# Attention of a two-layer decoder trunk: the order in which it takes its four tiles of queries is turned round

## The chip, the cores and the metric

One core of a Trainium2 chip runs the whole computation as one program. The metric is the device time in microseconds (us), as the median of several runs. Beside it stands one execution recorded by the hardware profiler, from which all rows below are taken.

## The reference, cut to what matters

The reference is a decoder trunk of two layers over 512 positions of 1024 features. Each layer is a mixer, a layer norm, a mixture of 32 experts (the top two of one group for each position), a second norm and a gated addition. The change touches only the core of the second layer's mixer:

```
def block(bi):                                   # 128 queries
    _, idx = lax.top_k(I, topk)                  # the 128 best causal keys of each query
    valid = idx <= tq[None, :, None]
    c_sel = jax.vmap(lambda c, i: c[i])(c_kv, idx)
    q_abs = jnp.einsum('bqhd,chd->bqhc', qh, w_uk)
    logits = jnp.einsum('bqhc,bqkc->bqhk', q_abs, c_sel) * scale
    logits = logits - slopes[None, None, :, None] * dist[:, :, None, :]
    prob = jax.nn.softmax(jnp.where(valid[:, :, None, :], logits, -jnp.inf), axis=-1)
    o = jnp.einsum('bqhc,chd->bqhd', jnp.einsum('bqhk,bqkc->bqhc', prob, c_sel), w_uv)
o = lax.map(block, jnp.arange(T // Q_BLOCK))     # 512 / 128 = 4 blocks
return o @ w_out
```

There are 16 heads of 64. A block of queries looks at no key behind its own last position, so block 0 has at most 128 keys, and block 3 has 512. Nothing passes from one block to another.

## The kernel before, in words

The program is a row of stages. Each is a block in which TensorE (PE), VectorE (DVE), ScalarE (ACT), GpSimd (POOL) and SyncE (SP, which issues most DMAs) have a list of instructions each, tied together by semaphores; between two stages all engines meet. Layer 0's mixer, experts and second norm come first. Then `latents()` (L1833) makes queries (`QH`), keys (`KH`) and values (`VH`) of layer 1 and the masks of the chosen keys (`DMASK`, L2109). Then comes `attention()` (L2127), then `out_projection(1, ...)` (L680, called at L2342), and then the experts of layer 1, whose weights stream in by DMA. The first loads of these weights are issued by SP in the output projection's block (L761, L770, L775), as their buffers are used by attention.

Attention does not gather keys: it makes the scores of all causal keys and masks those that were not chosen. Its work is 64 units, one for each tile `t` of 128 queries and each of the 16 heads `h` (L2130). A unit is `width[t]` = 128 (t + 1) keys wide. The steps of one unit, and the lines that do them:

- TensorE makes the scores in one of four PSUM banks (L2175).
- VectorE adds the mask and the distance penalty, keeps the smallest value (L2218) and writes one of eight buffers `LG`.
- ScalarE takes the exponential and its sum (L2247).
- VectorE takes the reciprocal of the sum (L2224, two units later).
- GpSimd multiplies the probabilities by it (L2271); for every fourth unit VectorE does it (L2229, three units later).
- TensorE transposes the probabilities, a block of 128 keys at a time, `t + 1` of them (L2184, six units later), into one of two PSUM banks.
- ScalarE copies them to SBUF (L2163 by way of L2208's helper, at L2251); for every fourth unit VectorE does it (L2208, seven units later).
- TensorE multiplies them with the values, for two units at once, in `2 (t + 1)` matmuls (L2196, eight units later).

TensorE's list goes two units a round: scores of units i and i + 1, transposes of i - 6 and i - 5, values of i - 8 and i - 7. There are 32 rounds with scores and four behind them without. The engines' lists are written out in the order of the units, so what a unit waits for also holds back what stands behind it. The transpose of unit j waits for the copy of unit j - 2 (L2182), which for j = 3, 7, 11, ... is VectorE's.

When the 16 heads of a tile are done, ScalarE copies the result, a half of the heads at a time, with rounding (`finish_high`, L2150), and VectorE takes the remainder (`finish_low`, L2156). They write the columns of that tile in `MCH` and `MCL`, which the output projection reads after the meeting. Beside all this ScalarE (L2260) and GpSimd (L2275) split the output projection's weights in a high and a low part, one row of 512 in every four units.

The order of the tiles is the tuple `ORDER`. It is read by `units` and by `mixed_of` (L2146), which names the tile that is finished.

Of the kernel before, what the change touches and what calls it, by code (L numbers as in the profile page):

```python
# [25 lines left out]
T = SEQ // P  # L26
# [24 lines left out]
def build(nc, A, out):  # L51
    ctx = ExitStack()
    ctx.enter_context(nc.allow_non_contiguous_dma(reason="small vectors to one feature per partition"))
    with ctx:
# [39 lines left out]
        def three(ap, b):  # L94
            return ap.rearrange("p (a b) -> p a b", b=b)
# [2030 lines left out]

        def attention():  # L2127
            n = "att"
            ORDER = tuple(range(T - 1, -1, -1))
            units = [(t, h) for t in ORDER for h in range(AH)]  # L2130
            N = len(units)
            LAG_R, LAG_D, LAG_T, LAG_V = 2, 3, 6, 8
# [13 lines left out]
            def mixed_of(half, nth):  # L2146
                t = ORDER[nth]
                return [m[:, 4 * half:4 * half + 4, t * P:(t + 1) * P] for m in (MCH, MCL)] + [three(PS[:, 6 + half, :], P)]
# [190 lines left out]
        layer_end(0, next_layer_loads, lambda sp, s_done: None, True)  # L2339
        latents()  # L2340
        attention()
        out_projection(1, second_products, [(s_cwout, 2)], load_first_1, load_half_way_1, load_after_products_1)  # L2342
        layer_end(1, lambda sp, inj: None, store_tiles, False)
# [46 lines left out]
```

How the kernel before makes its waits and increments, by code:

```python
            def wait_full(self, eng, j):  # L132
                eng.wait_ge(self.full, j + 1)
# [1 line left out]
            def wait_emptied(self, eng, j):  # L135
                o = self.owners[j]
                eng.wait_ge(self.emptied[o], self.owners[:j + 1].count(o))
# [10 lines left out]
            def done(self, ins):  # L148
                self.n += 1
                ins.then_inc(self.sem, 1)
                self.eng.wait_ge(self.sem, self.n)
# [5 lines left out]
            def wait(self):  # L157
                self.eng.wait_ge(self.sem, self.n)
# [18 lines left out]
            def act(self, act, t):  # L177
                for u in range(2):
                    act.wait_ge(self.full, 2 * t + u + 1)
                    act.activation(XT[:, 4 * u:4 * u + 4, t * P:(t + 1) * P], three(PS[:, self.bank(t) + u, :], P),
                                   ACT.Copy).then_inc(self.copied, 1)
# [1 line left out]
            def wait(self, eng, t):  # L183
                eng.wait_ge(self.copied, 2 * (t + 1))
# [18 lines left out]
            def dve_tile(self, dve, own, t, first_half=None):  # L203
                own.wait()
                dve.bn_aggr(mv[:, t, :], stats[:, 2 * t:2 * t + 2, :]).then_inc(self.var, 1)
                dve.wait_ge(self.var, t + 1)
                own.mark(dve.scalar_tensor_tensor(X[:, t, :], X[:, t, :], mv[:, t, 0:1], ln_g[:, :],
                                                  ALU.subtract, ALU.mult))
                dve.wait_ge(self.std, t + 1)
                own.done(dve.reciprocal(rstd[:, t:t + 1], rstd[:, 8 + t:9 + t]))
```

## Time and profile before

| what | us |
| --- | --- |
| median of 3 runs | 1601.47 |
| lowest and highest | 1599.45, 1601.72 |
| the profiled execution | 1597.89 |
| its span in the trace | 1596.0 |
| TensorE busy in the span | 1400.3 |
| VectorE, ScalarE, GpSimd busy | 449.6, 360.2, 249.1 |

The span reaches from the first to the last recorded instruction; the execution's own time also has what lies around it. Matmuls are pipelined, so the duration of one (in a timeline, the second number) is longer than the distance from its start to that of the next: what TensorE's work costs is best read from starts. In a timeline, neighbouring instructions of the same line and shape are merged in one row with their count. A 32 bit matmul or transpose of a unit is one or two recorded instructions. Busy time says nothing of who holds up whom; for that the waits are read.

### The profile page before, as it was taken

What the parts mean: (1) busy time and instruction counts of PE and PEld (TensorE: products, weight loads), DVE (VectorE), ACT (ScalarE), POOL (GpSimd) and SP (SyncE); (2) the same over time, 40 slices, a digit from 0 to 9 for tenths busy, and PEclk for the clock granted to TensorE, in tenths of its full rate; (3) what the DMA queues carried; (4) which work ended last, traced back from release to release, by engine and by line L of the source; (5) the groups of instructions that cost most, each with busy time, mean ns of one, the idle gap of its engine ahead of it and who ended that gap; (6) DMA issues with size and microseconds to landing.
All of it is one profiled execution on the core that took longest, in us unless ns stands there. A gap on an engine that the chain in (4) does not pass through costs nothing. (4 is left out here: it accounts for less than half of the span.)

```text
span 1596.0 us, 18000 instructions
## 1 busy us (share of the span) xinstructions
PE 1400.3 (88%) x6504; PEld 735.4 (46%) x6504; DVE 449.6 (28%) x1092; ACT 360.2 (23%) x724; POOL 249.1 (16%) x360
## 2 busy tenths in 40 slices
PE   6998898997787889889899988989987878899897
PEld 5886783332232333336666556843332323333246
DVE  3435361000000101029459453530000000011085
ACT  3224011111110101014546674101110101011141
POOL 0004001211111111110221352012211111111100
PEclk8999989999999999999899999989999999999999
DMA  8130777999999999994501003699999999999951
GB/s 294 53 116 24 277 290 292 419 428 431 428 428 429 427 430 429 424 373 172 212 1 53 1 1 125 251 362 396 427 429 429 428 431 427 429 429 428 399 221 53
DMA packets 79367, 482.64 MB, mean 302 GB/s; under 512 B 18432, under 2 KB 20484, under 8 KB 46536
## 3 DMA queue, kind: packets, MB, share of 16 engines
q1 hardware_dynamic: 66568, 462.71, 70.1%
q0 software_dynamic: 10240, 16.82, 2.8%
q10 hardware_dynamic: 2496, 2.25, 0.4%
q8 instruction: 41, 0.67, 0.2%
q14 instruction: 22, 0.18, 0.0%
HBM read 474.91 MB, written 23.59 MB: 312 GB/s over the span
## 5 line engine op out<-in xcount | busy, mean ns | idle before, releaser
L987 PE MATMUL PS<-wide,w 128*64 128x512 f32 x1984 | 448.2, 601 | 48.8 <-ACT w L1006 29.0
L1001 PE MATMUL PS<-slim,w 128*64 128x512 f32 x992 | 252.6, 655 | 78.3 <-issue 76.6
L987 PEld LDWEIGHTS PS<-wide,w 128*64 128x64 f32 x1984 | 136.6, 138 | 328.8 <-issue 258.7
L1001 PEld LDWEIGHTS PS<-slim,w 128*64 128x64 f32 x992 | 84.5, 149 | 241.0 <-issue 238.5
L1013 DVE TENSOR_TENSOR w<-w,PS 128x256 f32<-128x256 f32 x64 | 26.9, 421 | 538.2 <-ACT w L1010 538.2
L1010 ACT ACTIVATE w<-PS 128x256 f32<-128x256 f32 x64 | 24.5, 383 | 501.1 <-PE PS L987 501.1
L1581 POOL COPY w<-w 128x1 uint32 (+1 forms) x62 | 11.2, 181 | 658.8 <-ACT w L1714 658.8
L1714 ACT ACTIVATE w<-PS,w 128x512 f32<-128x512 f32 x62 | 42.6, 687 | 312.5 <-PE PS L1001 312.5
L1016 DVE COPY w<-PS 128x256 f32<-128x256 f32 x64 | 27.1, 424 | 296.9 <-PE PS L994 296.9
L960 POOL DMA_INDIRECT w<-x_rows,w x64 | 67.5, 1055 | 71.0 <-POOL w L1574 51.0
L966 POOL DMA_INDIRECT y_rows<-w x62 | 63.3, 1022 | 54.8 <-POOL w L1581 54.8
L972 PE MATMUL PS<-ident,w 128*128 128x128 f32 x256 | 42.8, 290 | 5.1 <-DMA w<-x_rows,w 5.0
L1006 ACT ACTIVATE w<-PS 128x512 f32<-128x512 f32 x64 | 38.2, 597 | 38.3 <-PE PS L972 36.5
L994 PEld LDWEIGHTS PS<-ident,w 128*128 128x128 f32 x128 | 20.1, 206 | 56.4 <-issue 52.7
L441 PE MATMUL PS<-x_high,w_high 128*128 128x512 f32 x96 | 38.7, 403 | 7.2 <-DVE w_low L374 7.2
L972 PEld LDWEIGHTS PS<-ident,w 128*128 128x128 f32 x256 | 36.8, 211 | 6.4 <-DMA w<-x_rows,w 6.4
L2247 ACT ACTIVATE w<-w 128x512 f32<-128x512 f32 (+3 forms) x64 | 35.6, 556 | 16.1 <-DVE w L2218 15.8
L441 PE MATMUL PS<-x_low,w_high 128*128 128x512 f32 x96 | 38.4, 400 | 0.0
L441 PE MATMUL PS<-x_high,w_low 128*128 128x512 f32 x96 | 38.3, 399 | 0.0
L1300 PE MATMUL PS<-gate_high,x_turned_low 128*128 128x512 f32 x96 | 38.0, 396 | 0.0
L1300 PE MATMUL PS<-gate_low,x_turned_high 128*128 128x512 f32 x96 | 38.0, 396 | 0.0
L1300 PE MATMUL PS<-gate_high,x_turned_high 128*128 128x512 f32 x96 | 37.9, 395 | 0.0
(299 smaller groups left out, 1948.0 us busy)
## 6 DMA issues: line engine op xcount, KB each, us to landing
wide<-in_moe_w_gu SPq DMA_DIRECT2D x124, 2048.0 KB, 25.5
slim<-in_moe_w_down SPq DMA_DIRECT2D x62, 2048.0 KB, 25.5
w<-in_moe_w_gu SPq DMA_DIRECT2D x4, 2048.0 KB, 12.1
wide<-in_ple_w_gate SPq DMA_DIRECT2D x4, 2048.0 KB, 14.6
w<-in_ab_w_in SPq DMA_DIRECT2D x2, 2048.0 KB, 13.9
w_in<-in_ab_w_in SPq DMA_DIRECT2D x2, 2048.0 KB, 7.5
out_raw<-in_ab_w_out SPq DMA_DIRECT2D x2, 2048.0 KB, 10.9
XT<-in_moe_w_down SPq DMA_DIRECT2D x2, 2048.0 KB, 21.1
```

Of the source, the lines that this page charges most:

```text
L441: m = pe.matmul(PS[:, j % 8, :], lhsT, rhs, start=(k == 0 and r == 0), stop=(k == KD - 1 and r == 2))
L960: pool.indirect_dma_start(out=xg[q], out_offset=None, in_=x_half, in_offset=bass.IndirectOffsetOnAxis(ap=index, axis=0), bounds_check=2 * ...
L966: pool.indirect_dma_start(out=y_rows, out_offset=bass.IndirectOffsetOnAxis(ap=index, axis=0), in_=ys[q], in_offset=None, bounds_check=4 * ...
L972: m = pe.transpose(PS[:, q, c * P:(c + 1) * P], xg[q].rearrange("p (f c) -> p c f", c=4)[:, c, :], ident[:, :])
L987: m = pe.matmul(PS[u * SLOTS:(u + 1) * SLOTS, 2 + q, :], xeT[q][:, k, :], gu[k].rearrange("p (a u c) -> p a u c", a=2, u=2)[:, :, u, :], s ...
L1001: m = pe.matmul(PS[u * SLOTS:(u + 1) * SLOTS, 6 + q, :], gT[:, k, :], dn[k][:, u * NB:(u + 1) * NB], start=(k == 0), stop=(k == FF // P - 1))
L1006: return act.activation(xeT[q].rearrange("p (u c) s -> p c u s", u=2), PS[:, q, :].rearrange("p (c u s) -> p c u s", c=4, u=2), ACT.Copy)
L1013: return dve.tensor_tensor(ga, sa, PS[:, 2 + q, FF // 2:FF], ALU.mult)
L1016: return dve.tensor_copy(gT.rearrange("p (u c) s -> p c u s", u=2), PS[:, 4 + q, 0:2 * P].rearrange("p (c u s) -> p c u s", c=2, u=2))
L1300: m = pe.matmul(PS[:, self.gate_bank(u), :], lhsT, rhs, start=(k == 0 and r == 0), stop=(k == KD - 1 and r == len(pairs) - 1))
L1714: act.activation(ys[q], PS[:, 6 + q, :], ACT.Copy, scale=R["gate_of"][:, bass.ds(expert(q, i), 1)]).then_inc(s_y[q], 1)
L2247: act.activation(g, g, ACT.Exp, bias=nmax[:, i:i + 1], scale=-1.0, accum_out=rsum[:, i:i + 1]).then_inc(s_p, 1)
```

## The change: what it does

Attention takes tile 0 (128 keys wide) first and tile 3 (512 wide) last; before, it took tile 3 first and tile 0 last. Heads, widths, buffers, lags and the engines' shares of the units stay as they are.

```diff
         def attention():
             n = "att"
-            ORDER = tuple(range(T - 1, -1, -1))
+            ORDER = tuple(range(T))
             units = [(t, h) for t in ORDER for h in range(AH)]
             N = len(units)
             LAG_R, LAG_D, LAG_T, LAG_V = 2, 3, 6, 8
```

## Rows read from the trace of the kernel before

**Rows 1.** The page: the span, and each engine's busy time.
```profile
span 1596.0 us, 18000 instructions
PE 1400.3 (88%) x6504; PEld 735.4 (46%) x6504; DVE 449.6 (28%) x1092; ACT 360.2 (23%) x724; POOL 249.1 (16%) x360
```

**Rows 2.** Waits, 891 to 976 us: who waited for whom: us, times, longest.
```profile
PE PS L2184 <- DVE w L2208: 8.9, 14, 1.0
```

**Rows 3.** Timeline, the opening: start, us, engine, line, shapes, [idle before <- releaser].
```profile
891.25 1.28 ACT L2247 ACT_TABLE_LOAD   x1 [0.27 <-PEq L1864]
891.29 4.90 PE L2175 MATMUL PS<-w,wide 64*128 64x512 f32 x16 [0.94 <-PEq L1864]
```

**Rows 4.** Timeline of TensorE under tile 3, the widest.
```profile
901.74 1.13 PE L2175 MATMUL PS<-w,wide 64*128 64x512 f32 x4
902.80 1.10 PE L2184 MATMUL PS<-ident,w 128*128 128x128 f32 x8
903.83 1.09 PE L2196 MATMUL PS<-w,XT 128*64 128x128 f32 x16
904.85 1.13 PE L2175 MATMUL PS<-w,wide 64*128 64x512 f32 x4
...
907.52 0.63 PE L2184 MATMUL PS<-ident,w 128*128 128x128 f32 x4 [0.95 <-DVE w L2208]
...
909.10 1.13 PE L2175 MATMUL PS<-w,wide 64*128 64x512 f32 x4
```

**Rows 5.** Timeline of ScalarE, one row under tile 3, four under tile 0.
```profile
913.33 0.19 ACT L2247 ACTIVATION_READ_ACCUMULATOR w<-w 128x1 f32 x1
...
966.02 0.58 ACT L2154 ACTIVATE mixed_high<-PS 128x512 fp32r<-128x512 f32 x1
...
967.78 0.62 ACT L2260 ACTIVATE w_out_high<-wide 128x512 fp32r<-128x512 f32 x1
968.30 0.39 ACT L2247 ACTIVATE w<-w 128x128 f32<-128x128 f32 x1
...
968.75 0.40 ACT L2247 ACTIVATE w<-w 128x128 f32<-128x128 f32 x1
```

**Rows 6.** Timeline of TensorE under tile 0, the narrowest.
```profile
959.03 0.49 PE L2175 MATMUL PS<-w,wide 64*128 64x128 f32 x4
...
960.87 0.49 PE L2175 MATMUL PS<-w,wide 64*128 64x128 f32 x4
...
966.37 0.49 PE L2175 MATMUL PS<-w,wide 64*128 64x128 f32 x4
...
967.90 0.49 PE L2175 MATMUL PS<-w,wide 64*128 64x128 f32 x4
...
969.36 0.44 PE L2196 MATMUL PS<-w,XT 128*64 128x128 f32 x4
969.73 0.49 PE L2175 MATMUL PS<-w,wide 64*128 64x128 f32 x4
970.15 0.44 PE L2184 MATMUL PS<-ident,w 128*128 128x128 f32 x2
970.52 0.44 PE L2196 MATMUL PS<-w,XT 128*64 128x128 f32 x4
...
973.80 0.97 PE L2196 MATMUL PS<-w,XT 128*64 128x128 f32 x8
```

**Rows 7.** Timeline of GpSimd and VectorE at the end.
```profile
971.87 1.27 POOL L2275 TENSOR_TENSOR w_out_low<-wide,w_out_high 128x512 fp32r<-128x512 f32 x1
...
972.37 0.85 DVE L2229 TENSOR_SCALAR w<-w 128x128 f32<-128x128 f32 x1
```

**Rows 8.** Windows: length, each engine's busy us (instructions), PEclk, DMA share, GB/s.
```profile
891.29:896.12 4.83, 4.83 (x16) 1.92 (x16) 3.70 (x14) 4.21 (x9) 1.60 (x3) 1.00 0.00 0
956.74:970.15 13.41, 11.21 (x98) 6.90 (x97) 7.52 (x54) 12.01 (x48) 8.94 (x16) 1.00 0.01 2
976.45:980.45 4.00, 4.00 (x11) 3.13 (x12) 0.00 (x0) 1.44 (x2) 0.00 (x0) 0.58 0.37 38
980.45:984.45 4.00, 4.00 (x19) 3.30 (x18) 0.57 (x1) 0.00 (x0) 0.00 (x0) 0.99 0.77 266
```

## The prediction, made before the change was run

> **What bounds the kernel now.** The page comes first: the span is 1596.0 us, with TensorE busy for 88% of it [rows 1]. A share of the whole says little about one stage, so the second view is the timeline of the stage that the change touches. Attention's first score matmul starts at 891.29 [rows 3] and its last product with the values, a row of 0.97 from 973.80, ends at 974.77 [rows 6]: 83.5 us, 5% of the span. The third view is who waited for whom in it. TensorE waited most for VectorE's copy of the turned probabilities, 14 times for 8.9 us [rows 2]; otherwise it worked. So attention is bound by TensorE's ordered list of work plus one short wait in every four units.
>
> A round of TensorE takes two units: their scores (S), the transposes (T) of the two units six earlier and the products (V) of the two units eight earlier. With the widest tile (3) S, T and V take 1.06, 1.03 and 1.02 us, start to start from 901.74 to 904.85, so 3.11 in all. The next round, 904.85 to 909.10, takes 4.25: its second transpose waited for the copy, 1.14 us lost [rows 4]. With the narrowest tile (0) S takes 0.42 (969.73 to 970.15), T 0.37 (970.15 to 970.52) and V 0.37 (969.36 to 969.73). That is 1.16 a round. The round from 967.90 to 969.73 takes 1.83, so its wait costs 0.67 [rows 6].
>
> Everything before the stage ends ahead of it. Behind it all engines meet, and only then do the output projection and the loads of the next experts' weights start. So what attention gains or loses passes on in full, and the step after it does not care which tile came last.
>
> **The change part by part.** It adds and removes no instruction. The same 64 units run, each with the same width and durations; only which tile stands at which place changes. TensorE's S, T and V work is therefore the same sum, whichever order they stand in, and a round in which the tile changes mixes two widths either way. What can change is TensorE's idle time. I count it at the opening, in the middle, and at the end.
>
> *Opening (rounds 0 to 8, that is, 5 S, 2 T and 1 V).* Before, with tile 3: from 891.29 to 901.74 [rows 3, 4] is 10.45 us, of which 5 x 1.06 + 2 x 1.03 + 1.02 = 8.4 is work, so 2.1 is idle. After, with tile 0, the work is 5 x 0.42 + 3 x 0.37 = 3.2. How long it takes is set by ScalarE: its table load runs from 891.25 to 892.53 [rows 3], one narrow exponential follows another at 0.45 (968.30 to 968.75), and a cast of the output weights takes a slot of 0.52 (967.78 to 968.30) [rows 5]. Transpose 2 waits for ScalarE's copy of unit 0, which stands behind seven exponentials and one cast: 892.53 + 7 x 0.45 + 0.52 = 896.2, plus the copy (about 0.3, an estimate from the 0.37 of a V group) makes 896.5. With transpose 3 and one V, the next round starts at about 897.2, so 5.9 us have gone, of which 2.7 are idle. Cost: +0.6.
>
> *Middle (rounds 10 to 60).* The waiting rounds are every second one: before, one of them has tile 3's scores (round 12), and four each those of tiles 2, 1 and 0. After, tile 0 has one (round 12) and tile 3 has four (48, 52, 56, 60). Tiles 1 and 2 keep theirs. Three waits grow from 0.67 to 1.14: +1.4. Against it: in the narrow tile, ScalarE's high half of the finished tile before it (0.58 at 966.02 [rows 5]) pushes its copies back and TensorE notices. The round from 966.37 to 967.90 takes 1.53 instead of 1.16, the one from 959.03 to 960.87 1.84 where its work, with the T and V of a 256 wide tile (about 1.17 by interpolation), is 1.6 [rows 6]. With tile 0 first no tile is finished under it, and under the wide tiles the rounds without the VectorE wait have no such gap (3.11 is all work). That gives back 0.6. Middle: +0.8.
>
> *End (round 62 and four rounds without scores: 1 S, 4 T, 5 V).* Before, with tile 0: 969.73 to 974.77 is 5.0 us [rows 6], with 0.42 + 9 x 0.37 = 3.75 of work, so 1.3 idle. One cause is in sight: VectorE's last multiplication took 0.85 us for 128 columns because it ran until GpSimd's subtraction, 1.27 from 971.87, was over [rows 7]. After, with tile 3, the work is 1.06 + 4 x 1.03 + 5 x 1.02 = 10.3. Is it covered? The slowest chain is that of unit 63. Its counterpart in round 14 (909.10) shows the exponential's sum read out at 913.33, for 0.19, so 4.4 after the round's start [rows 4, 5]; with a multiplication held behind GpSimd for up to 1.3 it is ready at 6.2. TensorE comes to transpose 63 only after S, three T pairs, one more transpose and three V, 1.06 + 3.09 + 0.5 + 3.06 = 7.7. So the chain is hidden and I take 0.3 of idle, for the copies between. Gain: -1.0. ScalarE's and VectorE's last halves (one 512 wide row each) are the same in both orders: 0.
>
> *Clock.* Right behind the stage, in the 4 us from 976.45, the granted clock had a mean of 0.58 and was 0.99 in the next 4 [rows 8]: TensorE had idled 1.7 us at the meeting (974.77 to 976.45), after rounds with much idle time. That stretch cost 0.42 x 4.0 = 1.7 us. It may vanish, since the rounds before the meeting are now dense (-1.7); a like stretch may appear in the thin opening (+1.7). In the opening before and in the narrow rounds before, thin too, the granted clock is 1.00 [rows 8]. I take 0 and keep both ends.
>
> Sum: +0.6 + 0.8 - 1.0 = +0.4 us. Against the profiled execution's own 1597.89 (span 1596.0) that is 1598.3. The median of the three runs is 1601.47, 3.6 above the profiled one, and they spread over 2.3, so the sum is added to the median: 1601.9. About 0.2%, 3.2 us, is what a measurement here can tell from no change.
>
> [...] Tile 0's thin stretch, from 956.74 to 970.15, has a granted clock of 1.00 [rows 8]. [...]
>
> **The rivals.** [...]
>
> *Faster: the end gives more than the middle takes.* The slowed stretch behind the stage goes (-1.7), all of the end's idle time goes (-1.3), the narrow rounds' 0.6 comes back and neither the waits nor the opening grow: -3.6, 1597.9. For it: the end is dense. Against it: the copy's wait is plainly wider with wide tiles, and a dense end does not shorten the meeting.
>
> *The short opening counts and the long end does not.* A reader may expect 10.45 - 5.9 = 4.5 us from the opening. For it: rows show the wide opening as slow. Against it: TensorE takes its list in order, so the wide rounds go to the end, 10.6 us instead of 5.0. If half of the longer end did overlap, it would be -2, within the bound, 1599.5.
>
> *That the order doesn't reach the work:* units, widths and the finished tile's place all follow the one tuple, so this has next to no chance; it would give 1601.5.
>
> **How the numbers follow.** Forecast 0.80, partial overlap or nothing 0.05 (both within 0.2%), faster rival 0.08, slower rival 0.07. Range 1598.8 to 1605.0: the sum with a clock stretch lost or won (1.7) and 1.4 for the three waits or the spread of the runs, on either side; the rivals' far ends are the 2 in 10 outside. Faster 0.08, same 0.85, slower 0.07.
>
> **What would show it.** The stage should last 83 to 85 us, from first score to last V. The opening should be about 6 us, the waits for the copy should sum to 10 or so, with rounds of 4.2 near the end, and the last five rounds should take 10 to 11 us with hardly an idle gap. The granted clock by stretch shows the opening and the first matmuls of the projection. A stage shorter than 80, or a half clock over tile 0, makes the prediction wrong.

## The result and the profile after

The changed kernel took 1610.42 us (median of 5 runs, 1607.28 to 1615.65) against 1601.47 before: a ratio of 1.0062 (95% interval 1.004 to 1.0083), slower by 9 us as the medians stand and by 9.9 as the ratio has it. Measured again in another session it was 1.0063 (1.0046 to 1.008). The prediction, 1601.9 with a range up to 1605.0, was wrong. What came was its slower rival, a clock that is lost in the opening and stays low through tile 0, to which it gave a chance of 0.07. (The kernel before has 5 runs here, with the same median as its first 3.)

The page's first lines answer to [rows 1]. This profiled execution took 1615.65 us, the slowest of its five:

```profile
span 1613.8 us, 18000 instructions
PE 1412.9 (88%) x6504; PEld 740.3 (46%) x6504; DVE 450.2 (28%) x1092; ACT 360.4 (22%) x724; POOL 248.7 (15%) x360
```

Same number of instructions, same work on VectorE, ScalarE and GpSimd, but 12.6 us more of TensorE's. Reordering adds no work, so part of it ran slower. The waits of the stage (885 to 990 us) answer to [rows 2]:

```profile
PE PS L2184 <- DVE w L2208: 9.4, 13, 1.0
PE PS L2184 <- POOL w L2271: 1.3, 1, 1.3
```

The wait for VectorE's copy is about what it was, 9.4 against 8.9. So neither a new wait nor a longer one holds the loss. The windows, with the same columns as [rows 8], show it. They are cut at the first scores, the fall, tile 1's first scores, the return, the last product, and (last row) the projection's start; fall and return lie up to 1 us ahead of their cuts:

```profile
893.67:898.40 4.73, 3.02 (x22) 2.12 (x22) 3.05 (x24) 4.72 (x18) 2.67 (x5) 0.95 0.00 0
898.40:906.73 8.33, 7.60 (x36) 4.01 (x36) 3.52 (x29) 5.69 (x26) 4.90 (x10) 0.50 0.01 2
906.73:926.00 19.27, 17.94 (x81) 9.07 (x80) 8.12 (x44) 11.74 (x41) 8.08 (x13) 0.52 0.00 1
926.00:986.94 60.94, 53.24 (x472) 33.31 (x472) 35.80 (x136) 44.67 (x118) 30.42 (x38) 1.00 0.01 1
988.62:992.62 4.00, 4.00 (x18) 3.31 (x19) 0.00 (x0) 1.45 (x2) 0.00 (x0) 1.00 0.37 38
```

The granted clock is the third number from the end. From 4 us after the first scores to 31.5 us after them it is 0.50 of full speed: the rest of tile 0 and most of tile 1. Behind that it is 1.00 to the end of the stage, and the stretch of [rows 8] behind attention, at 0.58 before, is gone (1.00). The stage lasts from 893.67 to 986.94, 93.3 us, where it took 83.5. The span of this execution is 17.8 us longer. Of that 9.8 are the stage, 1.1 the way from the projection to the experts' first transpose, 2.4 lie ahead of attention and 4.5 behind that transpose. The last two lie in code that the change doesn't touch, and they vary between executions of one program as well: in the 18 profiles of this document the first scores stand at 889.5 to 894.5.

What half a clock does is read from TensorE's timeline. First the opening, which answers to [rows 3]:

```profile
893.67 1.76 PE L2175 MATMUL PS<-w,wide 64*128 64x128 f32 x14 [0.95 <-PEq L1864]
895.87 0.48 PE L2175 MATMUL PS<-w,wide 64*128 64x128 f32 x2 [0.44 <-DVE w L2218]
896.28 0.56 PE L2184 MATMUL PS<-ident,w 128*128 128x128 f32 x2
896.78 0.49 PE L2175 MATMUL PS<-w,wide 64*128 64x128 f32 x4
898.56 0.95 PE L2184 MATMUL PS<-ident,w 128*128 128x128 f32 x2 [1.29 <-POOL w L2271]
...
900.06 0.80 PE L2175 MATMUL PS<-w,wide 64*128 64x128 f32 x4
900.79 0.69 PE L2184 MATMUL PS<-ident,w 128*128 128x128 f32 x2
901.41 0.70 PE L2196 MATMUL PS<-w,XT 128*64 128x128 f32 x4
902.03 0.80 PE L2175 MATMUL PS<-w,wide 64*128 64x128 f32 x4
...
904.76 0.80 PE L2175 MATMUL PS<-w,wide 64*128 64x128 f32 x4
```

From the first scores to round 10 (900.06) go 6.4 us. Before the fall TensorE works in short groups with gaps, among them 0.95 at the meeting and 0.44; it falls in the third gap, ahead of 898.56. The gap at the meeting can't be the cause alone, as the kernel before has it too (0.94, [rows 3]) and keeps its clock. Behind the fall S, T and V of the narrow tile take 0.73, 0.62 and 0.62 from start to start, where [rows 6] have 0.42, 0.37 and 0.37. Rounds 10 and 12 together take 4.70 (900.06 to 904.76). The end answers to [rows 4]; it is at full clock:

```profile
964.89 1.13 PE L2175 MATMUL PS<-w,wide 64*128 64x512 f32 x4
965.95 0.66 PE L2184 MATMUL PS<-ident,w 128*128 128x128 f32 x4
967.56 0.63 PE L2184 MATMUL PS<-ident,w 128*128 128x128 f32 x4 [0.95 <-DVE w L2208]
...
969.14 1.13 PE L2175 MATMUL PS<-w,wide 64*128 64x512 f32 x4
...
976.50 1.13 PE L2175 MATMUL PS<-w,wide 64*128 64x512 f32 x4
...
979.83 1.09 PE L2184 MATMUL PS<-ident,w 128*128 128x128 f32 x8 [0.15 <-ACT w L2163]
...
984.95 1.99 PE L2196 MATMUL PS<-w,XT 128*64 128x128 f32 x32
```

A waiting round takes 4.25 here too (964.89 to 969.14), and round 62 with what follows takes 976.50 to 986.94, 10.4 us, with 0.15 of idle time.

### The profile page after: what moved, and what is told of

It reads as the page before. It is cut to its first block and busy times, and to the rows that moved or that the text cites. A ratio compares the mean times of both kernels' runs of the same rounds, so it can differ in the third digit from the quotient of the medians.

```text
span 1613.8 us, 18000 instructions
## 1 busy us (share of the span) xinstructions
PE 1412.9 (88%) x6504; PEld 740.3 (46%) x6504; DVE 450.2 (28%) x1092; ACT 360.4 (22%) x724; POOL 248.7 (15%) x360
## 5 line engine op out<-in xcount | busy, mean ns | idle before, releaser
L1001 PEld LDWEIGHTS PS<-slim,w 128*64 128x64 f32 x992 | 83.5, 148 | 244.7 <-issue 242.5
L1010 ACT ACTIVATE w<-PS 128x256 f32<-128x256 f32 x64 | 24.5, 383 | 503.4 <-PE PS L987 503.4
L972 PE MATMUL PS<-ident,w 128*128 128x128 f32 x256 | 42.8, 291 | 4.9 <-DMA w<-x_rows,w 4.8
L2247 ACT ACTIVATE w<-w 128x128 f32<-128x128 f32 (+3 forms) x64 | 35.6, 557 | 23.6 <-DVE w L2218 23.5
L2184 PE MATMUL PS<-ident,w 128*128 128x128 f32 x160 | 30.6, 310 | 10.9 <-DVE w L2208 9.4
```

What stands on the lines that cost most here:

```text
L972: m = pe.transpose(PS[:, q, c * P:(c + 1) * P], xg[q].rearrange("p (f c) -> p c f", c=4)[:, c, :], ident[:, :])
L1001: m = pe.matmul(PS[u * SLOTS:(u + 1) * SLOTS, 6 + q, :], gT[:, k, :], dn[k][:, u * NB:(u + 1) * NB], start=(k == 0), stop=(k == FF // P - 1))
L2184: m = pe.transpose(PS[:, 4 + j % 2, kb * P:(kb + 1) * P], LG[j % LGS][:, kb * P:(kb + 1) * P], ident[:, :])
L2247: act.activation(g, g, ACT.Exp, bias=nmax[:, i:i + 1], scale=-1.0, accum_out=rsum[:, i:i + 1]).then_inc(s_p, 1)
```

## The experiments

Two theories stood at the start. The **clock theory**: the thin opening loses TensorE's clock, and the thin rounds of tiles 0 and 1 at half clock do not win it back. The **order theory**: the order itself costs (waits under wide tiles, a long end), and the clock is an accident of one execution. All profiles are read in the same way, in this table: the stage (first score to last product), the stretch at half clock in it, counted from the first scores, the way from the first scores to the output projection's first matmul, and the way from that to the experts' first transpose. All in us, of one execution each. The ratio is that of many runs (5 and 5 for after; then 4 to 12 of the version and 17 to 25 of the kernel before).

| kernel | ratio (interval) | half clock | stage | to projection | to experts |
| --- | --- | --- | --- | --- | --- |
| before (3, 2, 1, 0) | 1 | none | 83.5 | 85.2 | 76.0 |
| desc_again1, desc_again2 | one run each | none | 83.5, 83.5 | 85.2, 85.2 | 76.0, 76.0 |
| after (0, 1, 2, 3) | 1.0062 (1.004 to 1.0083) | 4 to 31.5 | 93.3 | 94.9 | 77.1 |
| asc_again | 1.0063 (1.0046 to 1.008) | 4 to 24.5 | 90.6 | 92.3 | 74.3 |
| asc_p3, asc_p4 | one run each | 4 to 24.5; 2.5 to 20 | 90.6, 89.1 | 92.3, 90.8 | 77.9, 74.4 |
| asc_fill, 24 fillers | 1.0028 (1.0017 to 1.004) | none | 87.3 | 89.0 | 75.2 |
| asc_fill9 | 1.0019 (1.0009 to 1.0028) | none | 84.5 | 86.2 | 78.7 |
| asc_fill9b | one run | 2.5 to 9.5 | 87.0 | 88.7 | 74.3 |
| asc_fill4 | 1.0016 (1.0002 to 1.003) | none | 84.5 | 86.2 | 78.5 |
| asc_kick | 1.0068 (1.0053 to 1.0084) | 4 to 11 | 91.3 | 93.0 | 79.1 |
| o0321 | 1.0038 (1.0024 to 1.0053) | 2.5 to 20 | 89.8 | 91.4 | 78.6 |
| o1230 | 1.0033 (1.002 to 1.0045) | 7.5 to 11 | 85.8 | 87.5 | 77.2 |
| o3012 | 0.9996 (0.9987 to 1.0005) | none | 82.6 | 84.3 | 78.8 |
| o3012b | 0.9991 (0.9982 to 1.0001) | none | 82.6 | 84.3 | 77.1 |
| desc_endfill | 1.0015 (1.0005 to 1.0025) | none | 83.5 | 86.2 | 78.5 |
| desc_endfill2 | one run | none | 83.5 | 86.2 | 74.4 |

### Does the fall belong to the changed kernel?

The changed kernel, unchanged, three more times.

asc_again:

> The changed kernel once more, with a second profile. Clock theory (TensorE's clock falls to half after the thin opening under tile 0 and stays there): the granted clock is again 0.50 from some us into attention until well into tile 1, the stage lasts 91 to 95 us from first score to last product, and the time is about 1.005 of the kernel before. Rival, that the fall is an accident of the one profiled execution and the extra time sits in the order itself (more waits for VectorE's copy, a longer end): the clock stays at 1.00, the stage lasts 84 to 86 us, and the ratio is again about 1.005.

asc_p3:

> The changed kernel, third profile. By the clock theory the fall 3 to 5 us after the first scores belongs to every execution, with a length that varies (31 and 24 us so far, stages of 93.3 and 90.6 us): again half clock for over 15 us, stage 88 to 94. If it is there only sometimes, a stage of 84 us at a clock of 1.00 will show now or in the fourth.

asc_p4:

> The changed kernel, fourth profile, with the same expectation as the third. The path from the first scores to the experts' first transpose took 172.0 and 166.6 us in the first two; I expect 165 to 173, against 161.2 in all three profiles of the kernel before.

The windows of asc_again, cut as above:

```profile
894.45:898.45 4.00, 3.03 (x22) 2.12 (x22) 2.32 (x20) 3.99 (x13) 1.94 (x4) 1.00 0.00 0
898.45:918.90 20.45, 18.05 (x78) 8.94 (x78) 9.35 (x62) 13.36 (x55) 10.87 (x19) 0.50 0.01 2
918.90:985.04 66.14, 57.81 (x510) 35.96 (x508) 38.83 (x151) 49.44 (x134) 33.45 (x43) 1.00 0.01 1
```

In four profiles of four the clock falls 2.7 to 4.2 us after the first scores, and it stays down for 17 to 27 us. The stages last 89 to 93 us; asc_again's 90.6 is a little under what was expected. The profiled executions of asc_p3 and asc_p4 took 1612.69 and 1599.18 us. The second is no slower than the kernel before, though its way from the first scores to the experts' first transpose is 4 us longer (165.1 against 161.2): its first scores already stand at 889.5, those of the kernel before at 891.3 to 893.3. So the time of one execution can't tell the two kernels apart; the many runs and the stretches can. In no profile of the kernel before does the clock fall in attention. The length of the stretch differs between executions of one program, and with it the stage. The changed kernel's five runs spread over 8 us (1607.28 to 1615.65), and the six of asc_again over 9 (1605.89 to 1614.92), against 6 for the 23 runs of the kernel before in that session (1596.64 to 1602.87).

### A dense opening in the changed order

`keep_running(pe, n, bank)` (L794) stands in the kernel already, for other stages. It issues n matmuls of the identity with itself, 128 columns of 32 bit, whose result nobody reads. Here they are called fillers.

```diff
                                 .then_inc(s_s, 1)
+                        if i in (4, 6, 8):
+                            keep_running(pe, 8, 7)
                         for j in (i - LAG_T, i - LAG_T + 1):
```

> Tile 0 first, as in the changed kernel, but TensorE gets three groups of eight 128 wide matmuls of the identity (24 in all, about 0.11 us each) in rounds 4, 6 and 8, where it otherwise waits. Clock theory: the opening is dense, the clock stays at 1.00, and the stage lasts 83 to 85 us; time 0.999 to 1.002 of the kernel before. Rival (the order itself costs): the fillers change nothing or add up to 2.6 us, the stage stays at 91 or more, ratio 1.005 or above. Third case: thin rounds under tile 0 lose the clock later even with a dense opening; then it falls after round 8, ratio about 1.004.

The clock stayed at 1.00 through the whole stage, so the third case did not come about either. But the ratio was 1.0028, not 0.999 to 1.002, and the stage 87.3. The timeline says why:

```profile
892.36 1.55 PE L2175 MATMUL PS<-w,wide 64*128 64x128 f32 x12 [0.95 <-PEq L1864]
893.83 2.05 PE L797 MATMUL PS<-ident 128*128 128x128 f32 x16
895.81 0.49 PE L2175 MATMUL PS<-w,wide 64*128 64x128 f32 x4
...
901.43 0.49 PE L2175 MATMUL PS<-w,wide 64*128 64x128 f32 x4
```

Eight fillers take 1.98 us (893.83 to 895.81), 0.25 each and not the 0.11 of my estimate (one filler is two recorded instructions, so eight are the x16 of the row), so the opening lasts 9.1 us. The estimate is about what one of the four instructions of a narrow S takes, 0.42 / 4. With fewer of them, `{4: 2, 6: 3, 8: 4}.get(i, 0)` in place of the eight, there are nine; with `{6: 2, 8: 2}` four.

> Tile 0 first with fewer fillers: 2, 3 and 4 matmuls of the identity in rounds 4, 6 and 8, nine in all. In the run with 24 of them a group of eight took 2.0 us, 0.25 each, so that the opening lasted 9.1 us instead of the 6 forecast; nine are 2.3 us, about the opening's idle time of 2.7. If the clock is the whole of the loss, it stays at 1.00, the opening lasts 6 to 7 us, the stage 83.5 to 85.5, and the ratio is 0.999 to 1.002, below that with 24 fillers (1.0028). If the order has a cost of its own, the stage stays at 87 or the ratio above 1.003 with a clock of 1.00. If nine do not suffice, the clock falls and the ratio is about 1.006.

> Tile 0 first with four fillers, two in each of rounds 6 and 8 (1 us of TensorE's time). It asks how much work the opening lacks. If four suffice, the clock stays at 1.00, the stage lasts about 84 us, as with nine, and the ratio is 1.000 to 1.003; if not, the clock falls in the opening, stage 90 to 93 us, ratio 1.004 to 1.008. I expect that four are too few.

TensorE's timeline of asc_fill9, from the first scores to tile 1's, and the last two rounds with scores:

```profile
894.45 1.54 PE L2175 MATMUL PS<-w,wide 64*128 64x128 f32 x12 [0.94 <-PEq L1864]
...
900.44 0.49 PE L2175 MATMUL PS<-w,wide 64*128 64x128 f32 x4
900.86 0.78 PE L2185 MATMUL PS<-ident,w 128*128 128x128 f32 x2
...
903.95 0.49 PE L2175 MATMUL PS<-w,wide 64*128 64x128 f32 x4
...
964.25 1.13 PE L2175 MATMUL PS<-w,wide 64*128 64x512 f32 x4
...
968.50 1.13 PE L2175 MATMUL PS<-w,wide 64*128 64x512 f32 x4
```

This is the changed order at full clock. The opening is 6.0 us, rounds 10 and 12 take 3.51 together (4.70 at half clock), the end from 968.50 to 978.94 takes 10.4, and the stage 84.5: one us more than the kernel before. So of the 9.8 us that the first profile's stage grew by, the order has 1.0 (with whatever the fillers add to it; with four of them the stage is 84.5 too) and the half clock 8.8. The ratios fell from 1.0063 to 1.0019 and 1.0016. Against my expectation four fillers held the clock in this profile as nine did. Nine are no guarantee, though:

> Tile 0 first with nine fillers once more, for a second profile. Attention: clock 1.00 and 84 to 85 us again. Behind it, if the loss of clock is a matter of the single execution, it may differ from the 13.6 us of the first profile; if it follows from a dense end, it is again 13.6.

```profile
892.60:899.60 7.00, 7.00 (x35) 5.46 (x34) 2.93 (x23) 4.93 (x22) 4.63 (x8) 0.53 0.00 0
899.60:977.51 77.91, 67.57 (x578) 41.15 (x576) 46.52 (x201) 59.62 (x174) 41.45 (x56) 1.00 0.01 2
```

In this execution of the same program the clock fell after all, 2.5 us after the first scores, and was back 9.4 us after them, still under tile 0; the stage took 87.0, not the 84 to 85 expected. So the fillers shorten or prevent the fall, and which of the two it is belongs to the single execution.

### Why does the clock stay down?

```diff
+                        if i in (10, 12, 14):
+                            keep_running(pe, 8, 7)
                         for j in (i - LAG_T, i - LAG_T + 1):
```

> Tile 0 first, the opening as in the changed kernel (so the clock should fall 3 to 5 us after the first scores), and 24 fillers behind the fall, eight in each of rounds 10, 12 and 14. If the clock stays low because the narrow rounds leave TensorE too little work, the dense groups bring it back by round 16, 10 us or more earlier than in the two profiles of the changed kernel (24 and 31 us after the first scores); the half clock then lasts under 15 us, and the stage 89 to 93 us with the fillers' own time. If it stays low for a time of its own, it comes back after 20 us or more, and the stage lasts 96 us or more.

```profile
894.00:898.30 4.30, 2.99 (x22) 2.08 (x22) 2.66 (x20) 4.29 (x15) 2.27 (x4) 0.98 0.00 0
898.30:904.80 6.50, 5.90 (x27) 4.89 (x28) 2.11 (x18) 2.90 (x14) 3.12 (x7) 0.50 0.02 4
904.80:985.30 80.50, 70.84 (x609) 44.57 (x607) 45.67 (x194) 59.59 (x172) 40.71 (x54) 1.00 0.00 1
```

The opening is untouched, and the clock falls as before, 4 us in. The first eight fillers stand from 901.08 on, and the clock is back by 904.8, within 11 us of the first scores, instead of 20 to 31.5. So the low clock doesn't last for a fixed time: in this profile, the only one of its kind, added work ended it sooner. What ends it without fillers isn't shown. In the four profiles of the changed kernel it returned under tile 1, in the third to the sixth of its eight rounds. The fillers here stand where TensorE doesn't wait, so the ratio, 1.0068, is no better than the changed kernel's.

### Other places for the narrow and the wide tile

Only the tuple is changed: `ORDER = (0, 3, 2, 1)`, `(1, 2, 3, 0)` and `(3, 0, 1, 2)`.

> Order of tiles 0, 3, 2, 1: the thin opening of the changed kernel, but the widest tile right behind it. Clock theory: the clock falls in the opening, and comes back soon after tile 3's scores start, since those rounds are dense; only tile 0's eight rounds are slow (13 us against about 10 at full clock), so the stage lasts 86 to 89 us and the ratio is 1.001 to 1.003. If the clock came back after a fixed time of about 27 us whatever is done, tile 3 runs slow too, and the stage lasts more than 95 us, ratio above 1.006. Rival (the order's end costs, no clock): the end is with a 256 wide tile, so ratio about 1.001 at a clock of 1.00.

> Order 1, 2, 3, 0: the opening is 256 wide, the end that of the kernel before. By the clock theory the question is whether an opening of middling width is thin enough: if it is, half clock from about 5 us on for 5 to 20 us and a ratio of 1.002 to 1.005; if not, stage 83 to 85 us, half clock only behind the stage as in the kernel before, ratio 0.999 to 1.001. If wide tiles late were the cost, the ratio would be above 1.002 with a clock of 1.00. I expect the clock to hold.

> Order of tiles 3, 0, 1, 2: the opening is the wide one of the kernel before, tiles 0 and 1 stand in the middle in rising order, and the end is wide (384). Clock theory with the opening as cause: the clock stays at 1.00, stage 83 to 85 us, ratio 0.999 to 1.002. If instead the thin rounds of tile 0 followed by tile 1 lose the clock wherever they stand: half clock after tile 0, stage 87 to 93 us, ratio 1.003 or above. Rival (wide tiles at the end cost): two thirds of the loss is there without any fall of the clock, ratio about 1.003.

> Order 3, 0, 1, 2 once more, to measure whether it beats both kernels (first measurement 0.9996 of the kernel before, interval 0.9987 to 1.0005). Attention: clock 1.00, stage 82.5 us, one less than the kernel before. If the routing stage takes its 3.5 us back as in the first profile, the ratio is 0.999 to 1.001; if that was chance, 0.997 to 0.999.

One window of each, first of o0321, then of o1230, then of o3012:

```profile
892.62:909.40 16.78, 14.64 (x57) 6.62 (x58) 6.70 (x47) 10.79 (x44) 8.70 (x15) 0.50 0.01 2
```

```profile
899.00:902.60 3.60, 3.60 (x24) 2.20 (x20) 1.17 (x7) 2.85 (x10) 1.49 (x3) 0.58 0.01 2
```

```profile
889.80:972.33 82.53, 72.14 (x608) 44.31 (x608) 49.51 (x231) 66.23 (x200) 46.16 (x64) 1.00 0.01 2
```

In o0321 the clock falls in the narrow opening and is back at 909.7, 6.7 us after the first scores of tile 3 (902.98). The stage (89.8) and the ratio (1.0038) lie above what I expected. The first rounds of tile 3 still have tile 0's narrow transposes and products in them, which may be why; and a return 20 us after the first scores is no sooner than in asc_p4, so this run doesn't show that wide rounds bring the clock back. In o1230 even an opening 256 wide lost the clock, against my expectation, 7.7 us in and for 3.4 us. In o3012 tile 0 stands right behind tile 3, whose work is still in its rounds, and the clock is 1.00 for the whole stage, though tiles 0 and 1 follow one another as in the changed kernel and the end is 384 wide. The same holds for o3012b. This speaks against the order theory's wide end, and in these two profiles thin rounds behind a full pipeline kept the clock, as they do in the three of the kernel before. The ratios of this order, 0.9996 and 0.9991, both have 1 inside the interval (0.9987 to 1.0005, 0.9982 to 1.0001). No version is shown to beat the kernel before.

### The half clock behind attention

```diff
                             m.then_inc(s_pv, 1)
+                    keep_running(pe, 10, 4)
```

This one starts from the kernel before, with the line behind TensorE's loop.

> The kernel before (tile 3 first) with ten fillers on TensorE behind the last product of attention, about 2.5 us, where it idled for 1.7 before the output projection, whose first matmuls then ran at half clock (1.7 us lost). Clock theory: no half clock behind the stage, 1.7 us gained and up to 1 lost by the fillers reaching past the meeting: ratio 0.999 to 1.0005. Rival (the fall has nothing to do with that idle time): half clock as before, ratio 1.000 to 1.001.

> The kernel before with the ten fillers at attention's end, second profile. In the first the half clock behind attention was gone, but the way from the projection's first matmul to the experts' first transpose took 78.5 us instead of 76.0. If the loss simply moves to the routing stage when the early stretch is gone, 78 to 79 again; if that is a matter of the single execution, 74 to 76 may show, as in two profiles of the rising order.

> The kernel before, unchanged, for a second profile. Open is why the runs whose clock never fell in attention are 0.15 to 0.2 per cent above the kernel before. Theory: the routing stage, 50 to 66 us after the output projection's start, loses more of the clock in them (13.6 us of full-clock time from the projection's start to 100 us behind it, against 10.2 in the one profile of the kernel before), and which of the two happens is a matter of the single execution; then this profile may show either, 5 to 14 us. Rival: the half clock right behind attention saves the later one; then every profile of this kernel shows both the early stretch and a loss of about 10.

> The same kernel once more, a third profile, with the same two readings: a loss of clock behind attention that varies between 5 and 14 us from one profile to the next, or 10 each time with the early stretch. The stage of attention should last 83.5 us with a clock of 1.00 in both.

The half clock behind attention was gone in both profiles with fillers, and there in all three without. Yet the kernel became slower, 1.0015. One us of that is the fillers' own (86.2 to the projection instead of 85.2). The rest is in the way to the experts: 78.5 in one profile, 74.4 in the other, 76.0 in each of the three of the kernel before. The 14 us from 52 us behind the projection's start, in desc_endfill, desc_endfill2, before, after and asc_p4:

```profile
1031.77:1045.77 14.00, 13.70 (x70) 13.36 (x70) 6.00 (x46) 3.93 (x12) 1.44 (x2) 0.54 1.00 419
```

```profile
1031.76:1045.76 14.00, 11.64 (x105) 10.67 (x104) 9.16 (x57) 3.82 (x12) 1.44 (x2) 1.00 1.00 418
```

```profile
1028.45:1042.45 14.00, 13.13 (x106) 12.54 (x106) 9.16 (x53) 4.09 (x13) 1.44 (x2) 0.88 1.01 426
```

```profile
1040.62:1054.62 14.00, 13.70 (x89) 13.27 (x89) 6.93 (x49) 3.93 (x12) 1.44 (x2) 0.63 1.00 415
```

```profile
1032.27:1046.27 14.00, 11.62 (x104) 10.64 (x103) 9.18 (x57) 3.82 (x12) 1.44 (x2) 1.00 0.99 415
```

This stretch, the end of the output projection and the start of the routing, is at half clock in one execution and at full clock in the other, of the same program. With the 4 us right behind attention it goes with the way to the experts in all 18 profiles. The granted clock of both, and that way:

| profiles | first 4 us | the 14 us | to experts |
| --- | --- | --- | --- |
| asc_again, asc_p4, asc_fill9b, desc_endfill2 | 1.00 | 1.00 | 74.3 to 74.4 |
| asc_fill | 1.00 | 0.88 | 75.2 |
| desc_again1, desc_again2 | 0.60, 0.62 | 1.00 | 76.0 |
| before | 0.58 | 0.88 | 76.0 |
| after, asc_p3, o1230, o3012b | 1.00 | 0.63 to 0.65 | 77.1 to 77.9 |
| o0321 | 0.57 | 0.63 | 78.6 |
| asc_fill9, asc_fill4, asc_kick, o3012, desc_endfill | 1.00 | 0.53 to 0.55 | 78.5 to 79.1 |

So the early stretch does cost what the prediction said: where the later one is at full clock, removing it brings 76.0 down to 74.4. In other executions the later stretch takes more than that back: 77.1 to 79.1 against 74.3 with both at full clock. In the measure of the expectations, the full-clock time lost from the projection's start to 100 us behind it, desc_again1 and desc_again2 have 8.6 us and asc_fill9b 6.8, where the profiles before them had 10.2 and 13.6. The theory that the loss varies between executions holds for the versions (asc_fill9 and asc_fill9b, desc_endfill and desc_endfill2 are pairs of one program). The rival, that the early stretch saves the later one, fits the three profiles of the kernel before but not o0321, which has both. Why the kernel before lost little or nothing of the clock in the later stretch in three profiles, and ten of the fifteen others lost much, isn't settled; three are few.

## Why the prediction was wrong

By its own steps:

- *What bounds the stage* held: TensorE's list of work and the wait for VectorE's copy, 9.4 us after.
- *The opening*, +0.6 with 5.9 us: 6.0 in asc_fill9 at full clock, 6.4 in the profile of after. The chain that was named, ScalarE's exponentials and a cast, set it. In the profile of after, the copies that the transposes at 898.56 wait for, ScalarE's of unit 0 (898.16) and VectorE's of unit 1 (898.64), start only behind seven exponentials and one cast. The row names GpSimd's multiplication instead, but those of units 0 to 2 had ended at 896.85. The size was partly luck: the exponentials follow one another at 0.39 and not 0.45, so ScalarE's copy starts 4.5 us in and not 4.9, and VectorE's copy, which the sum left out, comes behind it. In the prediction the opening counted only for its length. That TensorE is idle for nearly half of it was written down, and its effect on the clock was taken as 0.
- *The middle*, +0.8: at full clock it takes 68.06 us (900.44 to 968.50) against 67.99 (901.74 to 969.73), with 1.35 us less of work in it (8.4 + 3.75 before and 3.2 + 10.3 after lie outside, by the prediction's own terms). So its idle time is up by 1.4. The three wider waits came as forecast (4.25 for a waiting round at the end); the 0.6 expected back did not show. The narrow transposes still have to wait at times: in the rows of asc_fill9 the T row at 900.86 takes 0.78 where [rows 6] have 0.44.
- *The end*, -1.0 with 10.6 us: 10.4 with 0.15 idle, so -1.1. The multiplication held behind GpSimd came as forecast: in the profile of after VectorE's last one (981.14) takes 1.33, beside GpSimd's subtraction of 1.28 from 980.92, where the three before it take 0.47. Before, the last one took 0.85 where the three ahead of it took 0.27. The order's sum is +0.7 + 1.4 - 1.1 = +1.0 against +0.4, an error within 0.04% of the time.
- *The clock* is the step that failed: "I take 0 and keep both ends", with 1.7 us as the price of either end. The gain came, the stretch behind attention vanished. The loss wasn't one short stretch of that price but 17 to 27 us at half clock: the stages of the four profiles, 89.1 to 93.3, less the 84.5 of the same order at full clock, make 4.6 to 8.8 us. That is 0.27 to 0.32 us for each us at half clock, not 0.5, as the longer work takes up part of the waits.

Two readings behind that step were wrong. "In the opening before and in the narrow rounds before, thin too, the granted clock is 1.00" took rows from a full pipeline as evidence for an empty one. The opening of the kernel before is not thin: the windows in [rows 8] have TensorE busy for all 4.83 us, and its 16 matmuls are 512 wide. And a low clock was priced by the stretch in [rows 8], 4 us long, which was over after 4 us of dense products. Under the narrow rounds 0.50 lasted 17 to 27 us.

The slower rival had the mechanism. Its price by the rows: S, T and V of a narrow round take 1.97 at half clock (0.73 + 0.62 + 0.62) where [rows 6] have 1.16, which is 1.7 times as long, and with the waits rounds 10 and 12 take 4.70 against 3.51, 0.6 more each, which makes an estimated 4.8 us for tile 0's eight. But the low clock didn't end with tile 0. It went on under tile 1, and the median came to 1610. The chance of 0.07 rested on the rows of the step on the clock: 1.00 in the opening before and 1.00 under the thin tile 0 [rows 8]. The rows of after and of asc_kick show the case that those did not bear on. In an opening with 3.02 us of TensorE's work in its first 4.73 the granted clock is 0.50 from 4 us on, and with fillers in rounds 10 to 14 it is 1.00 again 11 us after the first scores and not 20 to 31.5.

What of the whole is shown: the half clock's 8.8 us in the first profile by asc_fill9 and asc_fill4 at full clock, and its cause by the versions together. With fillers in the opening the clock held in three profiles of four and fell for 7 us in the fourth, with the widest tile in the opening it held in both profiles of the order 3, 0, 1, 2, and added work ended it sooner in asc_kick. The mean of the changed kernel's four profiles from the first scores to the experts' first transpose is (172.0 + 166.6 + 170.2 + 165.1) / 4 = 168.5, against 161.2 in three of the kernel before: +7.3 us. The runs give +9.9 (0.0062 x 1601), with an interval from 6.4 to 13.3 that holds it. What stays open is the later stretch behind attention. It is the likely reason why asc_fill9 and asc_fill4, with 1.0 us for the order, lie 0.19 and 0.16% above the kernel before (in their profiles it is 78.7 and 78.5 to the experts against 76.0), but what decides its clock in an execution is not known.

## What to carry to other kernels

The pipeline over tasks of different size was best opened with the large ones here: not because of the time to fill it, which came out even with the time to empty it, but because the empty pipeline with small tasks left TensorE in gaps (3.02 us busy of the first 4.73, against 4.83 of 4.83 with the large ones), and the slow stretch outlasted them by far (17 to 27 us at a granted clock of 0.50, for an opening of 6). With the widest tile first the clock was 1.00 through the stage in all seven profiles; with the narrowest first and no fillers in its opening it fell to 0.50 in all six. This is shown for one kernel, whose opening with tasks of half the largest size lost the clock too, for 3.4 us. When a change makes a stretch of TensorE's list thin, price it with the rows of both clocks over the whole of what follows and give that case a real chance. A row that shows the clock holding is evidence only for a stretch whose pipeline is filled in the same way: tile 0 had 1.00 behind a full pipeline [rows 8] and 0.50 behind an empty one.

## What the runs showed that was not expected

- The clock fell with no long gap before it: the recorded idle times ahead of the fall in asc_p4, 2.7 us after the first scores, are 0.94 and 0.44 us.
- The same program loses the clock for different times, or not at all: 17 to 27 us in four profiles of the changed kernel; 0 and about 7 us in two of asc_fill9; 14 us at the start of the routing at 0.54 and at 1.00 in two of desc_endfill.
- Removing 1.7 us of half clock behind attention did not make the kernel faster: the ratio was 1.0015, as the fillers cost 1 us and a later stretch lost the clock in one of two executions.
- A filler, a 32 bit matmul of 128 columns, takes 0.24 to 0.25 us of TensorE's time at full clock (asc_fill) and 0.45 at half clock (asc_kick, eight from 901.08 to 904.66), so a group of eight costs 2 us or more wherever TensorE isn't waiting.
